# U and V of an expert side by side in one table, fetched by one gather

**Profiler page.** The page is one execution under the profiler, slowest core; times in us unless marked ns, Lnnn a source line. Parts: engine busy times, 40 slices in busy tenths (PEclk is TensorE's granted clock), DMA queues, the critical chain, the costliest instruction groups (busy, mean ns, idle before and its releaser), DMA issues.

```text
span 2243.6 us, 15893 instructions
## 1 busy us (share of the span) xinstructions
PE 1690.1 (75%) x4674; PEld 852.4 (38%) x4674; DVE 1355.8 (60%) x3240; ACT 383.9 (17%) x922; POOL 1147.6 (51%) x1028
## 2 busy tenths in 40 slices
PE   3997999998369778775786877668768876667676
PEld 1475886454124333331343333224334332222222
DVE  6654431242896665797546579954565887555654
ACT  1022000112011222211222212111322211111011
POOL 0000000000566466675657767775577677777775
PEclk9968999987689989997899999889998988888888
DMA  9841664273899989997999999999999999999997
GB/s 350 310 155 58 211 218 161 97 263 132 289 329 357 395 320 333 402 384 273 367 376 379 368 403 387 348 347 385 398 342 381 374 318 366 364 404 410 409 409 313
DMA packets 255011, 722.88 MB, mean 322 GB/s; under 512 B 24558, under 2 KB 49742, under 8 KB 254286
## 3 DMA queue, kind: packets, MB, share of 16 engines
q0 software_dynamic: 147456, 536.94, 63.1%
q1 hardware_dynamic: 107470, 184.93, 23.2%
HBM read 720.74 MB, written 1.05 MB: 322 GB/s over the span
## 4 chain that ended last, share of the span: by engine, by line
PE 45%; POOL 17%; DVE 14%; DMA 14%; issue 7%; ACT 3%; SPq 1%; DVEq 0%; ACTq 0%; POOLq 0%
POOL gring L1550 17%; PE PS L555 14%; DMA gring<-in_peer_v_dram,sel_idx 11%; PE PS L737 8%; PE PS L738 7%; PE PS L667 7%; DVE gring L1396 3%; PE PS L498 2%; PE PS L640 2%; PE PS L604 2%; DVE xs L1415 2%; DMA gring<-in_peer_u_dram,sel_idx 2%; PE PS L621 1%; ACT diags L971 1%; DMA wring<-in_w_ada_dram 1%
## 5 line engine op out<-in xcount | busy, mean ns | idle before, releaser
L1550 POOL DMA_INDIRECT gring<-in_peer_u_dram,sel_idx x512 | 577.6, 1128 | 792.2 <-DVE sel_g L1389 573.6
L737 PE MATMUL PS<-gring,diags 128*128 128x512 f32 x768 | 479.8, 711 | 434.5 <-ACT diags L971 226.1
L1396 DVE CUSTOM_DVE_ANT_0 gring<-gring,hs 128x1024 f32<-128x1024 f32 x512 | 619.3, 1222 | 298.5 <-DMA gring<-in_peer_u_dram,sel_idx 297.0
L1550 POOL DMA_INDIRECT gring<-in_peer_v_dram,sel_idx x512 | 569.8, 1113 | 285.0 <-PE PS L738 153.8
L738 PE MATMUL PS<-gring,diags 128*128 128x512 f32 x768 | 451.2, 673 | 0.0
L555 PE MATMUL PS<-wring,hTs 128*128 128x512 f32 (+3 forms) x968 | 413.0, 577 | 10.9 <-DMA wring<-in_hyb_w_in_dram 4.2
L737 PEld LDWEIGHTS PS<-gring,diags 128*128 128x128 f32 x768 | 147.2, 216 | 669.7 <-issue 398.3
L555 PEld LDWEIGHTS PS<-wring,hTs 128*128 128x128 f32 x968 | 181.6, 197 | 223.7 <-issue 222.6
L738 PEld LDWEIGHTS PS<-gring,diags 128*128 128x128 f32 x768 | 167.8, 218 | 226.6 <-issue 226.6
L971 ACT ACTIVATE diags<-consts,acts 128x128 f32<-128x128 f32 x384 | 136.5, 394 | 365.2 <-PE PS L738 323.2
L1415 DVE SCALAR_TENSOR_TENSOR xs<-gring,acts,xs 128x1024 f32<-128x1024 f32 x128 | 164.3, 1283 | 39.1 <-DMA gring<-in_peer_v_dram,sel_idx 31.8
(11 more groups left out here) (178 smaller groups left out, 1123.7 us busy)
## 6 DMA issues: line engine op xcount, KB each, us to landing
wring<-in_peer_w_q_dram SPq DMA_DIRECT2D x32, 1024.0 KB, 14.6
wring<-in_w_ada_dram SPq DMA_DIRECT2D x24, 1024.0 KB, 9.7
wring<-in_w_up_dram SPq DMA_DIRECT2D x44, 512.0 KB, 5.2
wring<-in_hyb_w_in_dram SPq DMA_DIRECT2D x20, 1024.0 KB, 9.4
wring<-in_w_in_dram SPq DMA_DIRECT2D x10, 1024.0 KB, 8.3
wring<-in_w_down_dram SPq DMA_DIRECT2D x10, 1024.0 KB, 5.0
wring<-in_hyb_w_out_dram SPq DMA_DIRECT2D x8, 1024.0 KB, 18.5
gring<-in_peer_u_dram,sel_idx POOLq DMA_INDIRECT x512, 6.6
```

Of the source, the lines that this page charges most:

```text
L737: pe.e.matmul(ybank[0], d, row[i % NG][:, 0:512], start=first, stop=last)
L1396: e.tensor_tensor_reduce(row[i % NG], row[i % NG], h[t], 1.0, 0.0, ALU.mult, ALU.add, acts[:, c:c + 1]).then_inc(dotted, 1)
L1550: gp.e.indirect_dma_start(out=row[i % NG], out_offset=None, in_=table, in_offset=bass.IndirectOffsetOnAxis(ap=sel_idx[:, c:c + 1], axis=0) ...
```

**Timings so far.**

| | before |
|---|---|
| time, median of 3 runs | 2245.87 us (2241.32 to 2260.2) |
| profiled execution: its own time, its span | 2245.65 us, 2243.6 us |
| granted TensorE clock, mean | 0.888 of full speed |
| busy: PE, DVE, ACT, POOL | 1690.1, 1355.8, 383.9, 1147.6 us |
| DMA: bytes, mean rate | 722.88 MB, 322 GB/s |

**Computes.**

```python
def peer_ffn(h, w_q, sub_keys, u_tab, v_tab):
    ...
        top_s, pos = lax.top_k(cand, PEER_TOPK)
        expert = jnp.take_along_axis(cand_idx, pos, axis=-1)
        g = jax.nn.softmax(top_s, axis=-1)
        u = u_tab[expert]
        act = jax.nn.gelu(jnp.einsum('thkd,td->thk', u, xc).astype(jnp.float32), approximate=False)
        w = (g * act).astype(xc.dtype)
        return jnp.einsum('thk,thkd->td', w, v_tab[expert])
```

**Change tried.** U and V are put side by side on the host, so that one gather of 128 rows of 8 KB brings both for a pick: 512 gathers in place of 1024, into a ring of eight slots of 8 KB. A slot is now free again when its V has been added. The gate is computed for four picks at a time, and V follows U by four picks. The order of the dense work is spread over the picks by its own total, not by `PACE`.

Room for the ring is made elsewhere: five weight slots in place of six (two more lie in the gather ring until it is needed), half of the mask, and three gain vectors in place of six, the other norms' gains being applied as columns while the transposed activations are copied out of PSUM. The weights are packed on the host in the order of the loads, so that each load is one line per partition, up to 8 KB, where it was up to four pieces of 2 KB before. The first small loads are split into two groups.

```diff
-NG = 10
-NW = 6
+NG = 8
+NW = 5
+NX = 2
+LAG = 4
...
-    experts = []
-    waiting = []
-    for now, past in zip(ROUNDS + [None], [None] + ROUNDS):
-        for j in range(16):
-            if now:
-                experts.append(waiting + [("u", *now, j)])
-                waiting = []
-            if past:
-                experts.append(waiting + [("v", *past, j)])
-                waiting = []
-        if now:
-            waiting = [("gate", *now)]
+    picks = [(*r, j) for r in ROUNDS for j in range(16)]
     at = [0]
 
     def upto(n):
-        while at[0] < min(n, len(experts)):
-            steps.extend(experts[at[0]])
+
+        while at[0] < min(n, len(picks) + LAG):
+            p = at[0]
+            if p < len(picks):
+                put("u", *picks[p])
+            if p % LAG == 0 and p:
+                put("gate", *picks[p - 1][:3], picks[p - 1][3] // LAG)
+            if p >= LAG:
+                put("v", *picks[p - LAG])
             at[0] += 1
...
-    together(16 + 32 * 7, PACE[0], c00, hybrid(1), choose(1, 0))
-    upto(16 + 32 * 8)
-    together(16 + 32 * 15, PACE[1], mla(0), choose(0, 1))
-    upto(16 + 32 * 16)
-    together(16 + 32 * 23, PACE[2], mla(1), choose(1, 1))
-    upto(16 + 32 * 24)
+    dense = pieces(choose(0, 0))
+    n = next(n for n, (part, _) in enumerate(dense) if ("pick", 0, 0, 0, 6) in part)
+    for part, _ in dense[:n + 1]:
+        steps.extend(part)
+    for end, dense in ((128, dense[n + 1:] + pieces(hybrid(1), choose(1, 0))), (256, pieces(mla(0), choose(0, 1))),
+                       (384, pieces(mla(1), choose(1, 1)))):
+        together(end - NG, dense)
+        upto(end + LAG)
...
-            def gate(l, t, hd):
-                c0 = 128 * t + 16 * hd
-                ac.wait_ge(dotted, 16 * round_n[(l, t, hd)])
-                ac.e.activation(acts[:, c0:c0 + 16], acts[:, c0:c0 + 16], ACT.Gelu).then_inc(act_done, 1)
+            def gate(l, t, hd, b):
+                c0 = 128 * t + 16 * hd + LAG * b
+                ac.wait_ge(dotted, LAG * gate_n[(l, t, hd, b)])
+                ac.e.activation(acts[:, c0:c0 + LAG], acts[:, c0:c0 + LAG], ACT.Gelu).then_inc(act_done, 1)
...
-            def weights(key, parts):
+            def weights(key, name, l, n):
+
                 s, _ = w_at[key]
                 if w_before[key]:
                     sp.wait_ge(*w_free[w_before[key]])
-                for col, w, r0, nk, c0, n in parts:
-                    src = w[r0:r0 + 128 * nk, c0:c0 + n].rearrange("(k p) n -> p k n", p=128)
-                    sp.e.dma_start(slot[s][:, 0:nk, col:col + n], src).then_inc(w_landed[s], 16)
+                at, cols = UNITS[name][n]
+                sp.e.dma_start(flat[s][:, 0:cols], a[name][l, at:at + 128 * cols].rearrange(
+                    "(p c) -> p c", p=128)).then_inc(w_landed[s], 16)
...
-            def gather(kind, table, l, t, hd, j):
-                i = gather_n[(kind, l, t, hd, j)]
+            def gather(l, t, hd, j):
+                i = pick_n[(l, t, hd, j)]
                 c = 128 * t + 16 * hd + j
                 if i >= NG:
-                    before = gathers[i - NG]
-                    if before[0] == "u":
-                        gp.wait_ge(dotted, dot_n[before[1:]])
-                    elif by_vector(before[4]):
-                        gp.wait_ge(row_added, add_n[before[1:]])
+                    was = picks[i - NG]
+                    if by_vector(was[3]):
+                        gp.wait_ge(row_added, add_n[was])
                     else:
-                        gp.wait_ge(summed, sum_n[before[1:]])
+                        gp.wait_ge(summed, sum_n[was])
                 gp.wait_ge(chosen, chosen_n[(t, l, hd // 2)])
-                gp.e.indirect_dma_start(out=row[i % NG], out_offset=None, in_=table,
+                gp.e.indirect_dma_start(out=gring[:, 2 * D * (i % NG):2 * D * (i % NG) + 2 * D], out_offset=None,
+                                        in_=a["peer_uv"],
                                         in_offset=bass.IndirectOffsetOnAxis(ap=sel_idx[:, c:c + 1], axis=0)
                                         ).then_inc(row_landed[i % NG], 16)
...
+    given["peer_uv"] = np.concatenate([given.pop("peer_u_2"), given.pop("peer_v_2")], 2).reshape(-1, 2 * D)
+    for name in WEIGHTS:
+        given[name] = packed(name, np.asarray(given[name]))
```

More of the change, by code:

```diff
@@ L39, with places, packed @@
 SPOTS = {0: (0, 512), 512: (1536, 64), 640: (512, 512), 1152: (1664, 64), 1224: (1024, 512), 1736: (1792, 512)}
+WEIGHTS = {"w_ada": (D, [(512 * i, 512) for i in range(12)]), "w_out": (512, [(0, 512), (512, 512)]),
+           "w_up": (D, [(256 * i, 256) for i in range(11)]), "w_down": (D_FF, [(0, 512), (512, 512)]),
+           "w_in": PROJ["win"], "hyb_w_in_2": PROJ["hyi"], "hyb_w_out_2": PROJ["hyo"], "mla_w_in_2": PROJ["mli"],
+           "mla_w_uq_2": PROJ["muq"], "mla_w_ukv_2": PROJ["mkv"], "mla_w_out_2": PROJ["mlo"], "peer_w_q_2": PROJ["wq"]}
+def places():
+    units = {}
+    for name, (K, cols) in WEIGHTS.items():
+        at, units[name] = 0, {}
+        for c0, n in cols:
+            for k0 in range(0, K // 128, 4):
+                wide = min(4, K // 128 - k0) * (2 * n if name == "w_up" else n)
+                units[name][(c0, k0)] = (at, wide)
+                at += 128 * wide
+    return units
+UNITS = places()
+def packed(name, w):
+    parts = []
+    for (c0, k0), _ in UNITS[name].items():
+        n = dict(WEIGHTS[name][1])[c0]
+        block = w[:, 128 * k0:128 * k0 + 512, :]
+        cols = [block[:, :, c0:c0 + n]]
+        if name == "w_up":
+            cols.append(block[:, :, D_FF + c0:D_FF + c0 + n])
+        unit = np.concatenate(cols, 2)
+        unit = unit.reshape(len(w), -1, 128, unit.shape[2]).transpose(0, 2, 1, 3)
+        parts.append(unit.reshape(len(w), -1))
+    return np.concatenate(parts, 1)
 def by_vector(j):
@@ L92, in order @@
     put("start")
+    put("columns")
     mods = ada()
@@ L194, in choose, with pieces, together @@
         yield from picking
-    experts = []
-    waiting = []
-    for now, past in zip(ROUNDS + [None], [None] + ROUNDS):
-        for j in range(16):
-            if now:
-                experts.append(waiting + [("u", *now, j)])
-                waiting = []
-            if past:
-                experts.append(waiting + [("v", *past, j)])
-                waiting = []
-        if now:
-            waiting = [("gate", *now)]
+    picks = [(*r, j) for r in ROUNDS for j in range(16)]
     at = [0]
     def upto(n):
-        while at[0] < min(n, len(experts)):
-            steps.extend(experts[at[0]])
+        while at[0] < min(n, len(picks) + LAG):
[6 more added lines that the diff above has]
+                put("v", *picks[p - LAG])
             at[0] += 1
-    def together(until, total, *slow):
-        first, spent = at[0], 0.0
-        for gen in slow:
+    def pieces(*gens):
+        n, found = len(steps), []
+        for gen in gens:
             for units in gen:
-                spent += units or 1.0
-                upto(min(until, first + int((until - first) * spent / total)))
+                found.append((steps[n:], units or 1.0))
+                del steps[n:]
+            found.append((steps[n:], 0.0))
+            del steps[n:]
+        return found
+    def together(until, dense):
+        first, spent, total = at[0], 0.0, sum(units for _, units in dense)
+        for part, units in dense:
+            steps.extend(part)
+            spent += units
+            upto(min(until, first + int((until - first) * spent / total)))
         upto(until)
@@ L229, in order @@
         pass
-    c00 = choose(0, 0)
-    while ("pick", 0, 0, 0, 6) not in steps:
-        next(c00)
-    together(16 + 32 * 7, PACE[0], c00, hybrid(1), choose(1, 0))
-    upto(16 + 32 * 8)
-    together(16 + 32 * 15, PACE[1], mla(0), choose(0, 1))
-    upto(16 + 32 * 16)
-    together(16 + 32 * 23, PACE[2], mla(1), choose(1, 1))
-    upto(16 + 32 * 24)
+    dense = pieces(choose(0, 0))
+    n = next(n for n, (part, _) in enumerate(dense) if ("pick", 0, 0, 0, 6) in part)
+    for part, _ in dense[:n + 1]:
+        steps.extend(part)
+    for end, dense in ((128, dense[n + 1:] + pieces(hybrid(1), choose(1, 0))), (256, pieces(mla(0), choose(0, 1))),
+                       (384, pieces(mla(1), choose(1, 1)))):
+        together(end - NG, dense)
+        upto(end + LAG)
     put("norm", "fin0")
@@ L286, in program @@
         emptied = [sem(f"emptied{i}") for i in range(NB)]
-        w_landed = [sem(f"w_landed{i}") for i in range(NW)]
+        w_landed = [sem(f"w_landed{i}") for i in range(NW + NX)]
         row_landed = [sem(f"row_landed{i}") for i in range(NG)]
-        l_first, l_x, l_bias0, l_bias1, l_gains, l_tabs, l_pool, l_gains2 = (
-            sem(n) for n in ("l_first", "l_x", "l_bias0", "l_bias1", "l_gains", "l_tabs", "l_pool", "l_gains2"))
+        l_first, l_cols, l_x, l_bias0, l_bias1, l_gains, l_tabs, l_pool, l_gains2 = (
```

(91 more changed lines are left out.)

82 lines of the change are left out of this document (42 added, 40 removed).

**After the run.** The kernel now needs 8.6% more time.

The changed kernel takes 2442.81 us, the median of 10 runs (2437.89 to 2449.05), against 2250.5 us (10 runs) for the kernel before on the same chips: a ratio of 1.0856, 95% interval 1.0828 to 1.0883. It is 192 us slower.

The account below looks back on a forecast made before the run. The prediction took the DMA engines to bound the kernel from about 570 us on. It summed 2246 - 41 - 38 - 15 - 10 + 15 to about 2155 us, then took 2115 us because lone gathers run faster and the line understates long packets; range 2010 to 2190.

Parts of the forecast that it names:

- What counts there is how many bytes a busy DMA engine moves: From about 570 us on: the DMA engines bind the kernel, with a share of 0.91 to 1.00 in every stretch.
- The saving on gather packets: Gather queue: packets halved, 73,700 fewer at about 9 ns each over 16 engines, 41 us less.
- a line through two queues: Estimate from 154 ns per 3.6 KB gather packet and 77 ns per 1.7 KB weight packet: about 9 ns per packet beside its bytes.
- The saving on weight packets: Weight loads, partly before the gathers: 2 KB pieces become 8 KB lines, about 67,000 packets fewer, 38 us less.
- The gaps in the first gather stretches: Gather stretches at DMA shares 0.91 and 0.94: about 38 us of gaps, of which even interleaving may give back 15 us.
- The 10 us for gains and norms: Fewer gain vectors and moved norms: 10 us less.
- table loads that hide behind the DMA, 15 us: 192 more gates, each a Gelu with a 1.28 us table load, mostly hidden behind the DMA: 15 us back.
- Half of GpSimd's work: One gather fewer per pick halves POOL's 1147 us of busy time, off the limit.
- the 792 us of waits: POOL's waits, to be halved by one gather fewer per pick, off the limit.
- The way in which it could end slower: Slots held until V is added leave too few rows in flight; DMA runs dry at 256 gates: 2290 us, chance 0.07.

**Why the prediction was wrong.**

The prediction was 2115 us with a range of 2010 to 2190, faster with a chance of 0.86. The kernel became slower, 2442.8 us.

**The main cause.** The time was lost because the row buffers are held longer, so that at times too few gathers are on their way and the DMA engines, which bound the kernel before, are left idle. One gather for U and V ties V's half of the slot to the moment when U is wanted, and U's half to the moment when V has been added; between the two stands the gate. With the merge undone and everything else kept, in the same space, the kernel took 2281.4 us: 161 us of the loss. Two more slots, paid for with two weight slots, gave 147 us back (one run). Late in the changed kernel at most 2 MiB of gathers were on their way for 48% of the time, before for 12%; over the whole kernel the DMA engines were idle for 544 us in place of 305 us. GpSimd's waits for slots rose from 234 to 1214 us, but that sum is no measure of the loss: with ten slots it was still 1044 us, for half of GpSimd's own work is gone.

**The second cause.** The merge forces small gates: in eight slots a gate of 16 picks has no room. With two gathers, gates of 16 in place of four took the kernel from 2281.4 to 2205.9 us, another 75 us. Before, V followed U by 16 picks; with four picks, V waits for a chain through dot, Gelu, multiplication and diagonal, and TensorE, which takes its work in order, waits with it. It waited 526 us for diagonals in the changed kernel; before, 226 us for diagonals and 208 us for rows of V to land. That the distance cost the 75 us, and not the 96 gates more, was not separated by a run. Part of the chain is an accident of the order, for the multiplication stood behind a dot that waited for the next landing. With the gate moved ahead of that dot the kernel took 2372.1 us, and with V's additions moved too, 2342.9 us.

So the account is 2248 us before; 2206 us with the packed weights, the new pacing and more room for the two rings; 2281 us with gates of four; 2443 us with the merge. The 42 us that the rest gains were not taken apart. Nor was the part of TensorE's granted clock, 0.848 on average against 0.888 before: products with rows of V took longer (a mean of 776 ns against 711 ns in the first of their two lines), and so slots were held longer, but no run shows how much of the loss this is.

Point by point:

- "What counts there is how many bytes a busy DMA engine moves": this step, on which the forecast rests, failed. It took the share of 0.91 to 1.00 as a property of the work, while it was a result of ten slots that came free early: from 570 to 2020 us the share fell to 0.82 to 0.89, and late in the kernel the rate from 409 to 343 GB/s. The engine that limits stays the limit only as long as it is fed, and the change altered how it is fed.
- The saving on gather packets, 41 us, came from a line through two queues with different work, and through an average packet of 3.6 KB: in the trace that is rows of 4096 bytes, 172 ns each, and for each gather 16 packets of 4 bytes, 9 ns each. The packets did become half as many (147456 to 73728), but a row of 8 KB took 344 ns, twice as long for twice the bytes. The queue was busy for 1416 us before and 1414 us after: 2 us. With ten slots it was busy for 59.5% of 2294.0 us, 1365 us, so there the 41 us are seen (51 us), and 8 KB rows ran late in the kernel at 421 GB/s against 409, 3% more. Why a row takes longer in the changed kernel is not shown. The Trainium skill, in "DMA: Bandwidth & Descriptors", section "Bandwidth", advises transfers of at least 1 MiB for three quarters of the peak. The gathers grew from 512 KB to 1 MiB, and the trace agrees with that as far as it goes: 343 GB/s late in the changed kernel is 79% of that section's 435.2 GB/s, but the 512 KB gathers before ran at 409 GB/s, 94%.
- The saving on weight packets, 38 us, was of the right size in DMA time: the queue's busy time fell from 23.2% of 2243.6 us to 19.3% of 2428.7 us, 520 to 469 us, 52 us, with 76400 packets fewer. In the changed kernel it went into idle time. Before the first gather, where the DMA is not always the limit, 7 us are seen (574.0 to 566.9 us), and none in the runs with ten slots, where GpSimd waited until 577 us.
- The gaps in the first gather stretches were to give back 15 us by the even interleaving. They grew: the shares of 0.91 and 0.94 fell to 0.87 and 0.82. With two gathers and gates of 16, and the dense work spread in the same way, they were 0.89 and 0.96. The 10 us for gains and norms were not measured by themselves.
- The gates were miscounted: 512 picks in fours are 128 gates, 96 more than before, and not 192 more. Their price was taken as table loads that hide behind the DMA, 15 us. The loads did rise (47 against 25 for Gelu in the whole run and, as other functions then load theirs again, 105 against 63 in all, 1.28 us each, 54 us of ScalarE), and ScalarE is busy for 19% of the span. The small gates cost 75 us. ScalarE's small share speaks for the distance from U to V and the wait in order, and against the loads, but the run that showed the 75 us changed both.
- Half of GpSimd's work went, as forecast (1147.6 to 586.2 us), and it brought nothing, also as forecast: it was off the limit. Of the 792 us of waits that the prediction wanted to halve, 573.6 us are the one wait before the first gather.
- The way in which it could end slower was named rightly, a slot held until V is added with too few rows in flight. It was priced as 0.7 us at each of 256 gates (there are 128), 2290 us, and given a chance of 0.07; the slot held until V is added cost 161 us, and the gates that it forces another 75 us. The rows before could have shown more: 512 KB come in 1.28 us at 409 GB/s, so ten slots that come free soon after landing cover about 13 us. Of eight slots of 1 MiB, four or five wait for their gate, and the three or four in flight cover 8 to 10 us, which is hardly the 7.9 us from issue to landing that the changed kernel shows as a median. This is a rough estimate, for the landing time grows with what is on its way (9.5 us as a median with ten slots), but it needed only the order of the steps and the landing times, 6.6 and 7.1 us before.

What stays open: with ten slots and the block's V moved forward the merged kernel took 2301.1 us, 20 us more than with two gathers and the same gates, although its late rate, 421 GB/s, is the highest measured here. From 1130 to 2020 us, with dense work, it keeps a DMA share of 0.89 to 0.92. From 570 us on TensorE waited 18.3 us for weights to land, with three weight slots, and not at all with two gathers and five, so the smaller weight ring may be a part of the 20 us; whether that is so, or whether still more slots for rows would help, was not tried.

**What to carry to other kernels.**

Where the profile shows DMA busy throughout, ask what keeps it fed: count the buffers, and for each how long it is held from issue to release, before and after the change. Merging two transfers saves issues and packets, but ties both buffers to the later release and the earlier issue; two consumers at different times want two rings, or slots enough for the longer hold. And a value that passes through three engines should be asked for many steps ahead, for an engine that takes its work in order waits with all that stands behind it.

**What the runs showed of the hardware.**

- A gather row of 8 KB is one packet: 512 gathers of 128 rows left 73728 packets, 144 for each gather (128 of 8192 bytes and 16 of 4 bytes), as many as for a gather of 4 KB rows (147456 for 1024). A row of 8 KB took 344 ns in the changed kernel and 332 ns with ten slots, a row of 4 KB 172 ns before.
- Longer rows gave little: 421 GB/s with 8 KB rows and 407 to 409 GB/s with 4 KB rows, both with the DMA busy throughout. The Trainium skill, "DMA: Bandwidth & Descriptors", section "Bandwidth", puts the ceiling of the fabric into SBUF at 435.2 GB/s; the rows here are at 94% and 97% of that.
- The total wait of TensorE does not tell its granted clock (a mean over stretches at its two levels, 1.2 and 2.4 GHz). From 2100 to 2160 us TensorE waited 23.9 us in the changed kernel, at 0.78 of full speed, and 23.3 us with two gathers and gates of 16, at 0.95; before, it waited 18.6 us at 0.83. The single waits differed: from 2020 to 2160 us the longest for a diagonal or a row was 6.3 us in the changed kernel and 3.6 us with gates of 16, but 4.7 us before. What set the clock is not shown.
